# Two products instead of three for half-filled token blocks: the high and low parts of 64 slots share one stationary block

**Trace summary.** One profiled execution on the slowest core, in us unless ns is written; L12 is line 12 of the kernel. 1 busy time (PEld: TensorE's weight loads), 2 busy tenths in 40 slices (PEclk: granted clock), 3 DMA queues, 4 the chain that ended last, 5 costly groups with the idle time before them and its releaser, 6 DMA issues.

```text
span 3169.5 us, 41154 instructions
## 1 busy us (share of the span) xinstructions
PE 3020.1 (95%) x16748; PEld 2611.7 (82%) x16748; DVE 1963.4 (62%) x2080; ACT 1622.7 (51%) x1752; POOL 33.1 (1%) x32
## 2 busy tenths in 40 slices
PE   8999999999999999998889988799999999999997
PEld 6889998887889998878778877678888878888886
DVE  5557665455566665556565466644675477558888
ACT  4456754454456754445444344344564365446775
POOL 0000000000000000000100001000000000000000
PEclk9999999999999999998999989899999999999999
DMA  6544445554544445552135521065685577458995
GB/s 234 185 161 148 147 173 190 192 193 159 190 157 147 147 176 188 188 192 109 67 141 187 198 95 67 33 259 184 242 303 197 180 284 282 178 193 298 358 356 209
DMA packets 84848, 601.23 MB, mean 190 GB/s; under 512 B 9408, under 2 KB 10176, under 8 KB 13120
## 3 DMA queue, kind: packets, MB, share of 16 engines
q1 hardware_dynamic: 80928, 586.75, 50.0%
q10 hardware_dynamic: 3744, 11.95, 1.0%
HBM read 597.61 MB, written 1.05 MB: 189 GB/s over the span
## 4 chain that ended last, share of the span: by engine, by line
PE 89%; DVE 7%; ACT 3%; issue 1%; DMA 0%; ACTq 0%; DVEq 0%; SPq 0%
PE actb L518 51%; PE acc L518 24%; PE dveb L518 12%; DVE wl L1974 2%; ACT wh L1282 2%; PE dveb L720 1%; PE dveb L676 1%; PE dveb L617 1%; DVE x L2019 0%; PE acc L839 0%; DVE mix_r L2212 0%; DVE U L2557 0%; DVE nrm L2089 0%; DMA con<-const 0%; DVE mix L2690 0%
## 5 line engine op out<-in xcount | busy, mean ns | idle before, releaser
L1974 DVE TENSOR_TENSOR wl<-raw,wh 128x2048 fp32r<-128x2048 f32 x407 | 932.6, 2293 | 576.4 <-ACT wh L1282 573.5
L518 PE MATMUL actb<-wh,x 128*128 128x512 f32 (+2 forms) x3888 | 1109.7, 366 | 26.3 <-DVE x L2019 14.6
L1282 ACT ACTIVATE wh<-raw 128x2048 fp32r<-128x2048 f32 x407 | 778.0, 1913 | 472.9 <-PE acc L518 236.9
L518 PEld LDWEIGHTS actb<-wh,x 128*128 128x128 f32 x3888 | 708.2, 190 | 145.6 <-issue 15.0
L518 PE MATMUL acc<-wh,x2m 128*128 128x512 f32 x2104 | 691.2, 398 | 19.8 <-DVE x2m L2129 9.4
L518 PE MATMUL actb<-wl,x 128*128 128x512 f32 (+1 forms) x1944 | 709.6, 365 | 0.0
L518 PEld LDWEIGHTS acc<-wh,x2m 128*128 128x128 f32 x2104 | 396.0, 188 | 103.4 <-DVE wl L1974 11.3
L1974 DVE TENSOR_TENSOR wl<-mix,wh 128x2048 fp32r<-128x2048 f32 x150 | 343.8, 2292 | 175.5 <-ACT wh L1282 172.3
L518 PEld LDWEIGHTS actb<-wl,x 128*128 128x128 f32 x1944 | 370.0, 190 | 56.0
L518 PE MATMUL acc<-wl,x2m 128*128 128x512 f32 x1052 | 411.0, 391 | 0.0
L1282 ACT ACTIVATE wh<-mix 128x2048 fp32r<-128x2048 f32 x150 | 287.5, 1917 | 175.8 <-PE acc L518 90.7
(11 more groups left out here) (372 smaller groups left out, 2787.8 us busy)
## 6 DMA issues: line engine op xcount, KB each, us to landing
raw<-stream SPq DMA_DIRECT2D x293, 1024.0 KB, 4.8
mix<-experts SPq DMA_DIRECT2D x150, 1024.0 KB, 4.8
raw<-experts SPq DMA_DIRECT2D x114, 1024.0 KB, 4.8
gain<-rows_w ACTq DMA_DIRECT2D x16, 512.0 KB, 4.0
mix<-const ACTq DMA_DIRECT2D x1, 1216.0 KB, 6.9
ht<-x_t SPq DMA_DIRECT2D x1, 1024.0 KB, 6.6
mix<-gmlp_w ACTq DMA_DIRECT2D x2, 512.0 KB, 4.8
out<-ht SPq DMA_DIRECT2D x2, 512.0 KB, 2.6
```

Of the source, the lines that this page charges most:

```text
L518: return pe.matmul(out, lhs, rhs, start=start, stop=stop, skip_group_check=True)
L1282: go(wh[:, d * SLAB:(d + 1) * SLAB], raw_at(m), ACT.Copy).then_inc(S["hi_done"], c.one("hi_done"))
L1974: TT(wl[:, d:d + SLAB], raw_at(m), asf(wh[:, d:d + SLAB]), ALU.subtract).then_inc(S["lo_done"], c.one("lo_done"))
```

**Old kernel.**

| quantity | value |
|---|---|
| time, median of 3 runs | 3172.55 us (3171.2 to 3173.54) |
| profiled execution, own time | 3171.33 us |
| profiled execution, span | 3169.5 us |
| TensorE matmul busy | 3020.1 us (95%) |
| VectorE busy | 1963.4 us (62%) |
| ScalarE busy | 1622.7 us (51%) |
| mean granted TensorE clock | 0.981 |
| DMA, mean over the span | 190 GB/s |
| chain that ended last | PE 89%, DVE 7%, ACT 3%, issue 1% |

**Reference program.**

```python
def moe_swiglu(x, w_router, w_gate, w_up, w_down):
    xt = x.reshape(Bsz * S, D)
    logits = (xt @ w_router).astype(jnp.float32)
    top_vals, top_idx = lax.top_k(logits, TOP_K)
    probs = jax.nn.softmax(top_vals, axis=-1)
    combine = jnp.sum(jax.nn.one_hot(top_idx, N_EXPERTS) * probs[..., None], axis=1)

    def expert(acc, params):
        wg, wu, wd, c = params
        return acc + c[:, None] * ((silu(xt @ wg) * (xt @ wu)) @ wd), None

    acc, _ = lax.scan(expert, jnp.zeros_like(xt), (w_gate, w_up, w_down, combine.T))
    return acc.reshape(Bsz, S, D)
```

**Modification.** An expert with two blocks of which the second can hold at most 64 slots is "packed": here that is rank 2 (at most 170 tokens) alone, the fifth to be worked. In its second block the stationary operand holds the high parts of 64 slots in its first 64 columns and their low parts in the other 64. Two products, with the high and with the low part of the weights, give 128 rows of which row s and row s + 64 belong together. For gate and up ScalarE copies the upper 64 rows out of PSUM, VectorE adds the lower 64, and SiLU and the multiplication work on 64 rows. For the down product the two halves are left apart; the one-hot matrix names each of the 64 slots twice, so that the scatter adds them.

```diff
+HALF = P // 2
+PACKED = tuple(b == 2 and 2 * T // (r + 1) <= P + HALF for b, r in zip(BLOCKS, ORDER))
...
+        fold = mix[0:HALF, 17280:17792]
...
+            def by_halves(bank, x, k, w, first, width, start, stop):
+
+                h, l = w
+                both = x[:, 0, k, P:2 * P]
+                mm(bank, both, h[:, first:first + width], start, False)
+                return mm(bank, both, l[:, first:first + width], False, stop)
...
-                            m = by_tokens(bank, source(i), f, b, w[f // 4], f % 4 * 512, 512, f == 0, f == KT - 1)
+                            if b and PACKED[i]:
+                                m = by_halves(bank, source(i), f, w[f // 4], f % 4 * 512, 512, f == 0, f == KT - 1)
+                            else:
+                                m = by_tokens(bank, source(i), f, b, w[f // 4], f % 4 * 512, 512, f == 0, f == KT - 1)
...
+                        n = HALF if b and PACKED[k // CHUNKS] else P
                         for f in range(2):
-                            m = pe.transpose(bank[:, f * T + b * P:f * T + (b + 1) * P],
-                                             HF[c.block][:, o + f * P:o + (f + 1) * P], c1("ident"))
+                            m = pe.transpose(bank[:, f * T + b * P:f * T + b * P + n],
+                                             HF[c.block][0:n, o + f * P:o + (f + 1) * P], c1("ident", n, 0, n))
...
+                                if b and PACKED[i]:
+                                    m = by_halves(acc[:, 2 * b + dh, :], h2v[:, k % 2], f, w, f * D + dh * 512, 512, first, last)
+                                else:
+                                    m = by_tokens(acc[:, 2 * b + dh, :], h2v[:, k % 2], f, b, w, f * D + dh * 512, 512, first, last)
...
                 def silu(k, b, full):
...
+                    if b and PACKED[k // CHUNKS]:
+                        go(fold, actb[HALF:P, u % 2, :], ACT.Copy).then_inc(S["half_out"], c.one("half_out"))
+                        act.wait_ge(S["half_sum"], c.next("half_sum"))
+                        go(SIL[c.block][0:HALF, o:o + T], fold[:, 0:T],
+                           ACT.Silu).then_inc(S["sil_ready"], c.one("sil_ready"))
...
                 def slots_lo(i, g):
...
+                    last = TT(lo[:, :, 0:w], b[:, :, 0:w], asf(hi[:, :, 0:w]), ALU.subtract)
+                    if PACKED[i]:
+                        last = TT(hi[:, :, P + HALF:T], b[:, :, P:P + HALF], asf(hi[:, :, P:P + HALF]), ALU.subtract)
...
                 def mul(k, b):
...
+                    if b and PACKED[k // CHUNKS]:
+
+                        dve.wait_ge(S["half_out"], c.next("half_out"))
+                        TT(fold, fold, actb[0:HALF, u % 2, :], ALU.add).then_inc(S["half_sum"], c.one("half_sum"))
+                        dve.wait_ge(S["half_sum"], c.own("half_sum"))
+                        dve.wait_ge(S["sil_ready"], c.next("sil_ready"))
+                        TT(HF[c.block][0:HALF, o:o + T], fold[:, T:2 * T], SIL[c.block][0:HALF, o:o + T],
+                           ALU.mult).then_inc(S["h_mul"], c.one("h_mul"))
+                        return
...
+                        last = TT(lo[:, :, 0:w], b2[:, :, 0:w], asf(hi[:, :, 0:w]), ALU.subtract)
+                        if packed:
+                            last = TT(hi[:, :, P + HALF:T], b2[:, :, P:P + HALF], asf(hi[:, :, P:P + HALF]), ALU.subtract)
```

More of the change, by code:

```diff
@@ L268 @@
 tab_in gmlp_in gv_arg gv_std top_logits col_ready bc_ready dt_arg dt_ready ec_arg ec_ready g_ready xt_ready x_new ml_ready y_ready
-eid_ready logits_out sel_ready oh_ready oht_ready y_out sc_full sc_done gelu_ready gv_ready ya_ready yp_ready cqk_ready rope_ready silz_ready qd_exp qd_ready rv_ready u_got wt_ready
+eid_ready logits_out sel_ready oh_ready oht_ready y_out sc_full sc_done half_out half_sum gelu_ready gv_ready ya_ready yp_ready cqk_ready rope_ready silz_ready qd_exp qd_ready rv_ready u_got wt_ready
 st_ready vn_ready top_arg top_exp comb_ready""".split()
@@ L732, in down @@
                             for f in range(2):
-                                m = by_tokens(acc[:, 2 * b + dh, :], h2v[:, k % 2], f, b, w, f * D + dh * 512, 512,
-                                              k % CHUNKS == 0 and f == 0, k % CHUNKS == CHUNKS - 1 and f == 1)
+                                first, last = k % CHUNKS == 0 and f == 0, k % CHUNKS == CHUNKS - 1 and f == 1
+                                if b and PACKED[i]:
+                                    m = by_halves(acc[:, 2 * b + dh, :], h2v[:, k % 2], f, w, f * D + dh * 512, 512, first, last)
+                                else:
+                                    m = by_tokens(acc[:, 2 * b + dh, :], h2v[:, k % 2], f, b, w, f * D + dh * 512, 512, first, last)
                             if k % CHUNKS == CHUNKS - 1 and b * 2 + dh < 2 * BLOCKS[i] - 1:
@@ L1404, in slots_hi @@
                     act.wait_ge(S["t_full"], c.next("t_full"))
-                    go(x[:, 0, g * per:(g + 1) * per, 0:n], dveb[:, k % 2, :].rearrange("p (k t) -> p k t", k=per),
+                    w = P + HALF if PACKED[i] else n
+                    go(x[:, 0, g * per:(g + 1) * per, 0:w], dveb[:, k % 2, :].rearrange("p (k t) -> p k t", k=per)[:, :, 0:w],
                        ACT.Copy).then_inc(S["x_hi"], c.one("x_hi"))
@@ L1416, in silu @@
                     o = (k % 2) * 512 + b * T
-                    go(SIL[c.block][:, o:o + T], actb[:, u % 2, 0:T],
-                       ACT.Silu).then_inc(S["sil_ready"], c.one("sil_ready"))
+                    if b and PACKED[k // CHUNKS]:
[3 more added lines that the diff above has]
+                           ACT.Silu).then_inc(S["sil_ready"], c.one("sil_ready"))
+                    else:
+                        go(SIL[c.block][:, o:o + T], actb[:, u % 2, 0:T],
+                           ACT.Silu).then_inc(S["sil_ready"], c.one("sil_ready"))
                 def muls(k):
@@ L1446, in moe @@
                         u = c.add("dve_unit") - 1
-                        w = BLOCKS[(k - 1) // CHUNKS] * P
+                        w = BLOCKS[(k - 1) // CHUNKS] * P - (HALF if PACKED[(k - 1) // CHUNKS] else 0)
                         act.wait_ge(S["t_full"], c.next("t_full"))
@@ L2143, in onehot @@
                     for t in range(2):
-                        last = TS(oh[:, t * T:t * T + n], slots[:, 0:n], perm[:, 16 + 8 * t + r:17 + 8 * t + r], None,
-                                  ALU.is_equal)
+                        w = P + HALF if PACKED[i] else n
+                        place = perm[:, 16 + 8 * t + r:17 + 8 * t + r]
+                        last = TS(oh[:, t * T:t * T + w], slots[:, 0:w], place, None, ALU.is_equal)
+                        if PACKED[i]:
+                            last = TS(oh[:, t * T + w:(t + 1) * T], slots[:, P:w], place, None, ALU.is_equal)
                     last.then_inc(S["oh_ready"], c.one("oh_ready"))
@@ L2153, in slots_lo @@
                     dve.wait_ge(S["x_hi"], c.next("x_hi"))
-                    TT(x[:, 1, g * per:(g + 1) * per, 0:n], dveb[:, k % 2, :].rearrange("p (k t) -> p k t", k=per),
-                       asf(x[:, 0, g * per:(g + 1) * per, 0:n]), ALU.subtract).then_inc(S["x2_ready"], c.one("x2_ready"))
+                    b = dveb[:, k % 2, :].rearrange("p (k t) -> p k t", k=per)
+                    hi, lo = x[:, 0, g * per:(g + 1) * per], x[:, 1, g * per:(g + 1) * per]
+                    w = P if PACKED[i] else n
+                    last = TT(lo[:, :, 0:w], b[:, :, 0:w], asf(hi[:, :, 0:w]), ALU.subtract)
+                    if PACKED[i]:
+                        last = TT(hi[:, :, P + HALF:T], b[:, :, P:P + HALF], asf(hi[:, :, P:P + HALF]), ALU.subtract)
+                    last.then_inc(S["x2_ready"], c.one("x2_ready"))
                 def mul(k, b):
                     u = c.add("act_unit") - 1
+                    o = (k % 2) * 512 + b * T
+                    if b and PACKED[k // CHUNKS]:
[6 more added lines that the diff above has]
+                        return
                     dve.wait_ge(S["sil_ready"], c.next("sil_ready"))
-                    o = (k % 2) * 512 + b * T
                     TT(HF[c.block][:, o:o + T], actb[:, u % 2, T:2 * T], SIL[c.block][:, o:o + T],
@@ L2194, in moe @@
                         u = c.add("dve_unit") - 1
-                        w = BLOCKS[(k - 1) // CHUNKS] * P
+                        packed = PACKED[(k - 1) // CHUNKS]
+                        w = P if packed else BLOCKS[(k - 1) // CHUNKS] * P
                         dve.wait_ge(S["h_hi"], c.next("h_hi"))
-                        TT(h2v[:, (k - 1) % 2, 1, :, 0:w], dveb[:, u % 2, :].rearrange("p (f t) -> p f t", f=2)[:, :, 0:w],
-                           asf(h2v[:, (k - 1) % 2, 0, :, 0:w]), ALU.subtract).then_inc(S["h_ready"], c.one("h_ready"))
+                        b2 = dveb[:, u % 2, :].rearrange("p (f t) -> p f t", f=2)
+                        hi, lo = h2v[:, (k - 1) % 2, 0], h2v[:, (k - 1) % 2, 1]
```

(4 more changed lines are left out.)

**Predicted.** The prediction took TensorE to bound the packed expert, busy all 195 us: -29.9 us for removed products plus 3.5 us for the first two steps' waits gave -26.4 us, so 3146 us, between 3139 and 3158.

**After the run.** New time over old: 0.9947, so faster.

| kernel | median | lowest to highest | ratio to before, 95% interval |
|---|---|---|---|
| before | 3171.28 us | 3171.01 to 3173.54 (5 runs) | |
| with the change | 3155.53 us | 3154.58 to 3157.01 (5 runs) | 0.9947 [0.9936, 0.9958] |

The change saves 15.8 us. The predicted 3146 us asked for 26 us; the measured time lies inside the range of 3139 to 3158 us that went with it. The span of the profiled execution fell from 3169.5 to 3152.8 us.

What follows compares the result with a forecast made beforehand.

Steps and rivals of the forecast that it cites:

- TensorE sets the pace, and 12 products fewer in each of 11 steps give 29.9 us: Fifth expert worked: TensorE busy all 195 us; removing 8 gate/up and 4 down products a step, 0.227 us each, saves 29.9 us.
- The next slab is split 9.7 us after a step's first slab came free, and ordinary steps just fit: Fifth expert's ordinary steps: next step's second slab split after some 9.7 us with handoffs, TensorE wants it after 10.0 us.
- The rival that the prediction named: Copy and add cost some 3 us more, split slab late every step, time near 3175 us; chance of slower 0.03.
- The first two steps wait, 3.5 us in all: Fifth expert's first two steps: down product still has 12 products, slab needed 1.8 us earlier; 3.5 us charged for both.
- All other steps are ordinary: Fifth expert after its first two steps: ordinary steps just fit; the sum charges no wait for steps with gather or scatter.
- Transposes cost what they did: Packed expert's steps: transposes counted at 0.97 us in TensorE's need; the sum has no term for a change in them.
- The change acts in the packed expert only: Around the fifth expert: one-block experts behind it only start earlier; the sum has no term for the expert before.

**Why the prediction saved two fifths too much: right on the products, wrong on what stands beside them.**

The main cause, outright: the 132 products that the change takes from TensorE are worth 29.9 us, and about 14 us of it are given back, most of it because adding the halves makes ScalarE and VectorE split the next weight slab late. With the same work in another order, the next slab split before SiLU waits for the sum, the kernel took 3147.32 us (ratio 0.9919 [0.9903, 0.9936]) where the change took 3155.53 us (0.9947 [0.9936, 0.9958]). With the addition left out altogether (copy, sum and its waits gone, so that the low-part half never reaches the result) it took 3146.86 us, no better than the reordering. And the same copy and sum put alone into the kernel before, with all three products kept, took 3175.30 us beside 3172.03 us, a ratio of 1.0009 [0.9999, 1.0018]. So most of the loss is neither the added work nor TensorE's own side, but lateness against a TensorE that had become faster. The rest are slower transposes and a one-hot matrix that is made late: with these two taken away as well, the kernel took 3141.54 us beside 3172.89 us (0.9904 [0.9887, 0.9922]).

Point by point:

- *TensorE sets the pace, and 12 products fewer in each of 11 steps give 29.9 us.* Right. With all side costs away the stretch of the packed expert is 29.90 us shorter than before (177.74 against 207.64 us).
- *The next slab is split 9.7 us after a step's first slab came free, and ordinary steps just fit.* Right: it was 9.4 us, and the last four steps of the expert lose only 0.08 us each to it (14.41 us, 14.33 us when reordered). The rival that the prediction named, a detour longer than its rows say, did not come about.
- *The first two steps wait, 3.5 us in all.* The wait was right in size, 2.06 and 1.60 us, but not its cost, and this term of the sum was too small. Each wait added some 0.28 us beyond its idle (read from the kernel before with copy and sum alone: its waits of 1.11 and 0.88 us made the steps 1.40 and 1.17 us longer). And behind the 2.06 us TensorE's granted clock was 0.52, its level of 1.2 GHz, so that the 3.5 us behind it ran at some 0.43 us a product. By the step lengths the clock took 15.93 - (13.85 - 8 x 0.227) - 2.06 - 0.28 = 1.55 us; a little of it, up to 0.05 us, is the transposes of this step. The two steps cost 6.0 us, not 3.5. The Trainium skill (TensorE: Matmul & The Clock Gate, "What's actually happening") says that the array's default is the throttled 1.2 GHz, which activity releases to 2.4 GHz; the trace agrees in its two levels, 0.52 and 1.00 by window. In the trace of a kernel that differs from the change only in making a part of the one-hot matrix later (the last point) the same wait of 2.06 us left the clock at 1.00, and the step took 14.43 us: whether these 1.5 us are paid was luck as far as the runs show.
- *All other steps are ordinary.* This step failed. In the two steps with both a gather and a scatter, three results in a row take the two banks by turns, and the scatter needs the bank of the packed hidden values back. VectorE takes their low parts only behind the late slab, and TensorE waited 1.26 us for them in each (1.55 us by the steps' length, 18.11 against 16.56 us when reordered): 3.1 us. In the kernel before, the same bank was free 2.4 us before the scatter began (2752.01 and 2754.42 us).
- *Transposes cost what they did.* This failed too: with 64 rows they were left out of the sum as no slower, and are slower. The weight load of the first 64-row transpose behind 128-row ones comes 0.17 us late, and each of 11 steps is some 0.22 us longer; with all 128 rows transposed again, on top of the reordering, the ordinary steps went from 14.33 to 14.09 us. That is 2.4 us. The Trainium skill (TensorEngine Tiling (Array Packing), "Key Properties") says that changing the tiling mode, not just the tile, drains TensorE; the trace fits this, with those 0.17 us of idle ahead of all 11 such loads (1.9 us in all), though no run shows whether a 64-row load is such a change, or separates draining from other causes of a late load. The load itself is not longer, 138 ns on the mean against 139 for 128 rows.
- *The change acts in the packed expert only.* It was taken for granted, and wrong. Its one-hot matrix, made one expert earlier, has two more instructions of VectorE, 0.25 us each, ahead of the evictions that TensorE waits for there. The wait grew from 1.74 to 2.00 us, the clock behind it was 0.51 for some 3.5 us, and the step grew from 10.73 to 12.57 us: 1.8 us for 0.26 us of lateness. With the two instructions moved behind the evictions the wait was 1.67 us, the clock stayed at 1.00, and the step took 10.65 us. At this place the clock fell in all four traces with the wait of 2.00 us and in none of the four with 1.67 or 1.74 us.

The account: -29.9 (products) + 6.0 - 0.2 (first two steps, the transposes of the second taken out) + 3.1 (gather steps) + 2.4 (transposes) + 0.3 (ordinary steps) + 1.8 (one-hot) = -16.5 us; the spans of the two profiled executions differ by 16.7 us and the medians by 15.8 us. The account is that of these two traces, and 1.5 us of its first cost is the clock that stayed up in another. Of the 10 us by which the forecast saved too much, two fifths are costs that it never looked for (transposes, one-hot), and the rest is the late slab, whose chain it had measured rightly but followed to one of its two takers, and priced without the clock.

**What to carry to other kernels.**

When products are taken from an engine that sets the pace, list everything that the other engines make for it in program order and ask of each when it is now ready and when it is now wanted, in every kind of step and not in the commonest one alone. A new wait between two in-order engines should stand behind the work that the pacing engine wants next: here one weight split on each engine, moved ahead of the wait, was worth 8.2 us between the medians (3155.53 and 3147.32 us), half of what the change itself had gained. Price a wait of TensorE by the clock that may fall behind it as well, and keep an odd shape out of a run of equal ones if the full shape costs no more.

**What the runs showed of the hardware that was not expected.**

- A short wait can cost much more than itself, and its length did not settle whether it does. Behind 2.00 and 2.06 us the granted clock was 0.51 and 0.52 for some 3.5 us, which cost about 1.55 us each time; but behind the same 2.06 us it stayed at 1.00 in the trace of the kernel that makes a part of the one-hot matrix later. In the trace of the change itself a wait of 1.88 us that ended at 1381.75 us was followed by 1.00 and one that ended at 1817.56 us by 0.55, and one of 2.54 us (1929.02) by 1.00. What decides it stays open.
- Two transposes of 64 rows behind two of 128 made each step 0.22 us longer than four of 128 rows, though the 64-row ones write half the columns.
- A wait cost some 0.28 us beyond its idle even where the clock stayed up. The starts of the products show where: the idle is counted from the end of the product before, and that lasts 0.39 us where the next one usually starts 0.227 us behind it, which makes 0.16 us; and behind the first product after the wait the second starts 0.34 us later instead of 0.227 (2675.14 and 2675.48 in the trace of the kernel with that part of the one-hot matrix made later), which makes 0.11 us.
